# Norms two and three split by column halves, the row scale moved behind the products

**Trace summary.** The page is one execution under the profiler, slowest core; times in us unless marked ns, Lnnn a source line. Parts: engine busy times, 40 slices in busy tenths (PEclk is TensorE's granted clock), DMA queues, the critical chain, the costliest instruction groups (busy, mean ns, idle before and its releaser), DMA issues.

```text
span 1349.6 us, 17717 instructions
## 1 busy us (share of the span) xinstructions
PE 1304.4 (97%) x6582; PEld 1047.9 (78%) x6586; DVE 1059.4 (78%) x929; ACT 850.9 (63%) x740; POOL 6.5 (0%) x43
## 2 busy tenths in 40 slices
PE   6999999998999999999999999999999999999996
PEld 5989999987877888667888866788876678887664
DVE  5775454456867997889988788998878899987886
ACT  5343333343637676778776677777767787666774
POOL 0000000000000000000000000000000000000000
PEclk9999999999998999999999999999999999999999
DMA  9745555554039998999999899999989999998991
GB/s 327 231 162 176 187 187 187 188 187 153 20 120 394 393 367 315 377 393 394 394 394 393 314 392 394 395 394 394 375 313 395 395 393 394 394 387 314 393 394 54
DMA packets 194222, 419.18 MB, mean 311 GB/s; under 512 B 8544, under 2 KB 40800, under 8 KB 194144
## 3 DMA queue, kind: packets, MB, share of 16 engines
q1 hardware_dynamic: 193136, 415.83, 83.7%
q10 hardware_dynamic: 1008, 2.24, 0.5%
HBM read 416.99 MB, written 1.05 MB: 310 GB/s over the span
## 4 chain that ended last, share of the span: by engine, by line
PE 91%; DVE 6%; issue 2%; ACT 1%; DMA 0%; DVEq 0%; ACTq 0%
PE bank L1361 56%; PE bank L1666 20%; PE bank L1683 6%; DVE low L998 2%; PE bank L1739 2%; PE bank L1697 1%; PE bank L1658 1%; DVE low L826 1%; PE bank L1535 1%; PE bank L1370 1%; PE bank L1745 1%; PE bank L1642 1%; PE bank L1746 1%; PE bank L1556 0%; DVE newton L846 0%
## 5 line engine op out<-in xcount | busy, mean ns | idle before, releaser
L998 DVE TENSOR_TENSOR low<-ring,w_hi 128x2048 fp32r<-128x2048 f32 x312 | 702.3, 2287 | 75.3 <-ACT w_hi L630 74.2
L630 ACT CAST w_hi<-ring 128x2048 fp32r<-128x2048 f32 x312 | 586.5, 1910 | 108.9 <-PE bank L1361 95.0
L1361 PE MATMUL bank<-w_hi,gT_hi 128*128 128x512 f32 x448 | 179.2, 400 | 0.0
L1361 PE MATMUL bank<-low,gT_hi 128*128 128x512 f32 x448 | 176.7, 394 | 0.0
L1361 PE MATMUL bank<-w_hi,gT_lo 128*128 128x512 f32 x448 | 176.6, 394 | 0.0
L1361 PE MATMUL bank<-xT_hi,w_hi 128*128 128x256 f32 (+1 forms) x512 | 143.1, 280 | 0.0
L1361 PE MATMUL bank<-xT_hi,low 128*128 128x256 f32 (+1 forms) x512 | 143.0, 279 | 0.0
L1361 PE MATMUL bank<-xT_lo,w_hi 128*128 128x256 f32 (+1 forms) x512 | 142.9, 279 | 0.0
L826 DVE TENSOR_TENSOR low<-ring,w_hi 128x2048 fp32r<-128x2048 f32 x56 | 126.3, 2287 | 20.3 <-ACT w_hi L546 20.2
L1666 PE MATMUL bank<-w_hi,gT_hi 128*128 128x512 f32 x352 | 141.0, 401 | 0.0
L1666 PE MATMUL bank<-low,gT_hi 128*128 128x512 f32 x352 | 138.7, 394 | 0.0
(11 more groups left out here) (248 smaller groups left out, 1708.5 us busy)
## 6 DMA issues: line engine op xcount, KB each, us to landing
ring<-in_od_exp_wg SPq DMA_DIRECT2D x112, 1024.0 KB, 10.4
ring<-in_od_exp_wu SPq DMA_DIRECT2D x112, 1024.0 KB, 11.2
ring<-in_od_exp_wd SPq DMA_DIRECT2D x112, 1024.0 KB, 11.2
ring<-in_ev_ffn_wg SPq DMA_DIRECT2D x11, 1024.0 KB, 5.2
ring<-in_ev_ffn_wu SPq DMA_DIRECT2D x11, 1024.0 KB, 5.1
ring<-in_ev_ffn_wd SPq DMA_DIRECT2D x11, 1024.0 KB, 4.8
ring<-in_ev_w_in SPq DMA_DIRECT2D x10, 1024.0 KB, 10.4
ring<-in_od_w_qkv SPq DMA_DIRECT2D x5, 1024.0 KB, 5.1
```

Of the source, the lines that this page charges most:

```text
L630: nc.scalar.copy(w_hi[:, (FRONT + i) % SPLITS, :], ring[q % RING][:]).then_inc(hi_ready, 1)
L998: nc.vector.tensor_tensor(low[q % RING][:], ring[q % RING][:], w_hi[:, (FRONT + i) % SPLITS, :].bitcast(F32), ALU.subtract).then_inc(lo_re ...
L1361: ins = mm(dst, fixed, moving, start=start and i == 0, stop=stop and i == 2)
```

**Starting point.**

| What | Value |
|---|---|
| median of three runs | 1353.22 us |
| time of the profiled execution, its span | 1351.32 us, 1349.6 us |
| TensorE (PE) busy | 1304.4 us, 97% |
| VectorE (DVE) busy | 1059.4 us, 78% |
| ScalarE (ACT) busy | 850.9 us, 63% |
| chain that ended last | PE 91%, DVE 6%, issue 2%, ACT 1% |
| mean granted TensorE clock | 0.991 |
| HBM | 417 MB read, 310 GB/s over the span |

**Computes.**

```python
def rms_norm(x, g):
    xf = x.astype(jnp.float32)
    y = xf * lax.rsqrt(jnp.mean(xf * xf, axis=-1, keepdims=True) + EPS)
    return (y * g.astype(jnp.float32)).astype(x.dtype)

def swiglu(x, wg, wu, wd):
    return (jax.nn.silu(x @ wg) * (x @ wu)) @ wd

# layer 0 (even)
h = h + conv_gmlp_mixer(rms_norm(h, ev_norm1_g[i]), ...)   # ends in a 1024 x 1024 product
h = h + swiglu(rms_norm(h, ev_norm2_g[i]), ev_ffn_wg[i], ev_ffn_wu[i], ev_ffn_wd[i])   # 1024 -> 2816 -> 1024
# layer 1 (odd)
h = h + swa_sink_attention(rms_norm(h, od_norm1_g[i]), positions, od_w_qkv[i], od_b_qkv[i], ...)
h = h + moe_swiglu(rms_norm(h, od_norm2_g[i]), ...)        # top 2 of 8 experts, 1024 -> 3584 -> 1024
out = rms_norm(h, final_norm_g)
```

**Patch.** Norms two and three go by column halves (k tiles 0 to 3, then 4 to 7) for both token tiles at once. `xn` becomes `h` times the gain alone, without the row scale `rstd`; the scale is applied to results. In the feed-forward the gate product is multiplied by a copy of `rstd` spread along the columns (`rb`, made by two small TensorE products of ones with a diagonal), and the up product's scale is applied when the branch is added to `h`. In q, k, v the scale is applied with the bias. The mixer's last products and the feed-forward's last products are ordered by column half, the first gate and up pieces are taken as two halves of k for all 256 tokens, and the first q piece now comes ahead of the k, v piece. One ScalarE and one VectorE split per norm move to another place.

```diff
--- before.py
+++ after.py
@@ -362,6 +367,8 @@
 
     ACC = (2, 3, 6, 7)
     NORM_BANKS = (0, 1, 4, 5)
+    HALF_BANKS = ((0, 1), (4, 5))
+    KV_BANKS, Q0_BANKS, Q1_BANKS = (0, 1), (2, 6), (3, 7)
...
+        def square_part(n, half, a):
+
+            i = 2 * half + a
+            act.wait_ge(h_added, 4 * (n - 1) + i + 1)
+            act.wait_ge(sq_ready, TT + 4 * (n - 1) + i)
+            nc.scalar.activation(f_g[:].rearrange("p c t -> p (c t)"), h[:, a, N * half:N * half + N], ACT.Square,
+                                 accum_out=ssq_half[:, a, half:half + 1]).then_inc(sq_ready, 1)
+
+        def turned_hi_half(n, half):
+
+            for a in range(TT):
+                act.wait_ge(norm_t, 4 * n + 2 * half + a + 1)
+                nc.scalar.copy(xT_hi[:, 4 * half:4 * half + 4, P * a:P * a + P],
+                               bank[HALF_BANKS[half][a]][:].rearrange("p (k t) -> p k t", k=4)).then_inc(xT_hi_ready, 1)
@@ -563,20 +582,18 @@
 
         def norm(n, p0):
 
-            norm_square(n, 0)
-            if n:
-                split_hi(p0)
-            turned_hi(4 * n, 0, NORM_BANKS)
-            split_hi(p0 + 1)
-            norm_square(n, 1)
-            turned_hi(4 * n, 1, NORM_BANKS)
-            split_hi(p0 + 2)
-
-
-        norm_square(0, 0)
+            for half in range(2):
+                for a in range(TT):
+                    square_part(n, half, a)
+                if half == 0:
+                    split_hi(p0 + 2)
+                turned_hi_half(n, half)
@@ -865,27 +881,44 @@
                 nc.vector.tensor_tensor(xT_lo[:, 4 * i:4 * i + 4, c], bank[banks[2 * a + i]][:].rearrange("p (k t) -> p k t", k=4),
                                         xT_hi[:, 4 * i:4 * i + 4, c].bitcast(F32), ALU.subtract).then_inc(xT_lo_ready, 1)
 
-        def norm(n, last, p0):
-
-            add_to_h(n - 1, last, ACC, 0)
-            norm_scale(n, 0)
-            split_lo(p0)
-            turned_lo(4 * n, 0, NORM_BANKS)
-            add_to_h(n - 1, last, ACC, 1)
+        def turned_lo_half(n, half):
+
+            for a in range(TT):
+                dve.wait_ge(xT_hi_ready, 4 * n + 2 * half + a + 1)
+                k, c = slice(4 * half, 4 * half + 4), slice(P * a, P * a + P)
+                nc.vector.tensor_tensor(xT_lo[:, k, c], bank[HALF_BANKS[half][a]][:].rearrange("p (k t) -> p k t", k=4),
+                                        xT_hi[:, k, c].bitcast(F32), ALU.subtract).then_inc(xT_lo_ready, 1)
+
+        def add_to_h(n, half, a, last, scale=None):
+
+            i = 2 * half + a
+            if i == 3:
+                dve.wait_ge(piece_used, last + 1)
+            else:
+                dve.wait_ge(acc_done, 3 * (n - 1) + i + 1)
+            c, acc = slice(N * half, N * half + N), bank[ACC[2 * a + half]]
+            if scale is None:
+                nc.vector.tensor_tensor(h[:, a, c], h[:, a, c], acc[:], ALU.add).then_inc(h_added, 1)
+            else:
+                nc.vector.scalar_tensor_tensor(out=h[:, a, c], in0=acc[:], scalar=scale[:, a:a + 1], in1=h[:, a, c],
+                                               op0=ALU.mult, op1=ALU.add).then_inc(h_added, 1)
+            dve.wait_ge(h_added, 4 * (n - 1) + i + 1)
+            nc.vector.tensor_tensor(xn[:, a, c], h[:, a, c], gain[n % 2][:, c], ALU.mult).then_inc(xn_ready, 1)
+
+        def norm(n, last, p0, scale=None):
+
+            dve.wait_ge(ld_gain[n % 2], 16 * (n // 2 + 1))
+            for a in range(TT):
+                add_to_h(n, 0, a, last, scale)
             split_lo(p0 + 1)
-            norm_scale(n, 1)
-            turned_lo(4 * n, 1, NORM_BANKS)
-            split_lo(p0 + 2)
-
-        def add_to_h(n, last, banks, a):
-
-            for half in range(2):
-                if (a, half) == (1, 1):
-                    dve.wait_ge(piece_used, last + 1)
-                else:
-                    dve.wait_ge(acc_done, 3 * n + 2 * a + half + 1)
-                hs = h[:, a, N * half:N * half + N]
-                nc.vector.tensor_tensor(hs, hs, bank[banks[2 * a + half]][:], ALU.add).then_inc(h_added, 1)
+            turned_lo_half(n, 0)
+            for a in range(TT):
+                add_to_h(n, 1, a, last, scale)
+            turned_lo_half(n, 1)
+            dve.wait_ge(sq_ready, TT + 4 * n)
+            then(nc.vector.tensor_tensor(ssq[:], ssq_half[:, :, 0], ssq_half[:, :, 1], ALU.add))
+            then(nc.vector.tensor_scalar(neg_var[:], ssq[:], -1.0 / D, -EPS, ALU.mult, ALU.add))
+            rsqrt((0, 1))
...
+        split_lo(FFN0)
 
 
         norm(1, FFN0 - 1, FFN0)
+        for a in range(TT):
+            nc.vector.tensor_scalar(diag[:, a, :], ident[:], rstd[:, a:a + 1], None, ALU.mult).then_inc(diag_ready, 1)
         for u in range(FU):
             g, up, d = ffn_pieces(u)
+            split_lo(up + 1)
+            if u == 0:
+                dve.wait_ge(spread_done, 1)
+                nc.vector.tensor_copy(rb[:], bank[7][:, 0:T]).then_inc(rb_ready, 1)
+                dve.wait_ge(rb_ready, 1)
+            dve.wait_ge(piece_used, g + 1)
+            nc.vector.tensor_tensor(f_g[:], bank[(0, 4)[u % 2]][:].rearrange("p (c t) -> p c t", c=2),
...
-            c0, w, b0 = ((NQ * HD, 2 * NKV * HD, 0), (0, N, 2), (N, N, 6))[c]
+            c0, w, b = ((NQ * HD, 2 * NKV * HD, KV_BANKS), (0, N, Q0_BANKS), (N, N, Q1_BANKS))[c]
             if a == 0:
                 dve.wait_ge(qkv_done, c + 1)
             else:
-                dve.wait_ge(piece_used, (QKV0 + 1, QKV0 + 3, QKV0 + 5)[c])
-            nc.vector.tensor_tensor(qkv[:, a, c0:c0 + w], bank[b0 + a][:, 0:w], b_qkv[:, c0:c0 + w],
-                                    ALU.add).then_inc(qkv_ready, 1)
+                dve.wait_ge(piece_used, (QKV0 + 2, QKV0 + 3, QKV0 + 5)[c])
+            nc.vector.scalar_tensor_tensor(out=qkv[:, a, c0:c0 + w], in0=bank[b[a]][:, 0:w], scalar=rstd[:, a:a + 1],
+                                           in1=b_qkv[:, c0:c0 + w], op0=ALU.mult, op1=ALU.add).then_inc(qkv_ready, 1)
 
         def rotate(a):
 
...
-        def rows_product(p, kts, xh, xl, banks, first, last, tiles=(0, 1)):
+        def turn_half(n, half):
+
+            for a in range(TT):
+                pe.wait_ge(xn_ready, 4 * n + 2 * half + a + 1)
+                for k in range(4):
+                    ins = nc.tensor.transpose(bank[HALF_BANKS[half][a]][:, P * k:P * k + P],
+                                              xn[:, a, N * half + P * k:N * half + P * k + P], ident[:])
+                ins.then_inc(norm_t, 1)
+
+        def rows_part(p, kts, xh, xl, half, first, last, tiles=(0, 1)):
 
             pe.wait_ge(lo_ready, p + 1)
             for a in tiles:
+                for kk, k in enumerate(kts):
+                    c = slice(N * half, N * half + N)
+                    ins = mm3(bank[ACC[2 * a + half]][:], True, (hi(p, 2)[:, kk, c], lo(p, 2)[:, kk, c]),
+                              (xh[:, k, P * a:P * a + P], xl[:, k, P * a:P * a + P]), first and kk == 0, last and kk == 1)
+                if (a, half) == (1, 1):
+                    ins.then_inc(piece_used, 1)
+                elif last:
+                    ins.then_inc(acc_done, 1)
...
+        def columns_part(p, dst, half):
+
+            pe.wait_ge(lo_ready, p + 1)
+            for c in range(2):
+                for k in range(4 * half, 4 * half + 4):
+                    for i, (w, t) in enumerate(((hi(p, KT), xT_hi), (hi(p, KT), xT_lo), (lo(p, KT), xT_hi))):
+                        ins = mm(dst[:, T * c:T * c + T], w[:, k, P * c:P * c + P], t[:, k, :],
+                                 start=half + c + k + i == 0, stop=k == KT - 1 and i == 2, skip_group_check=True)
+            if half:
+                ins.then_inc(piece_used, 1)
...
-        def columns_product(p, dst, tiles=None):
+                                  (xh[:, k, P * a:P * a + P], xl[:, k, P * a:P * a + P]), first and kk == 0, False)
...
-            t0, t1 = (0, T) if tiles is None else (P * tiles[0], P * tiles[0] + P)
             for c in range(2):
                 for k in range(KT):
-                    ins = mm3(dst[:, T * c + t0:T * c + t1], False,
+                    ins = mm3(dst[:, T * c:T * c + T], False,
                               (hi(p, KT)[:, k, P * c:P * c + P], lo(p, KT)[:, k, P * c:P * c + P]),
-                              (xT_hi[:, k, t0:t1], xT_lo[:, k, t0:t1]), k == 0, k == KT - 1)
-            if tiles != (0,):
-                ins.then_inc(piece_used, 1)
-
-        def tokens_product(p, k0, nk, w, banks, tiles=(0, 1), signal=None):
+                              (xT_hi[:, k, :], xT_lo[:, k, :]), k == 0, k == KT - 1)
+            ins.then_inc(piece_used, 1)
@@ -1453,60 +1524,76 @@
         for c in range(2):
             columns_product(B0 + c, bank[c])
 
-        def mixer_out(i, tiles=(0, 1)):
-            rows_product(WOUT0 + i, OUT_KT[2 * i:2 * i + 2], yT_hi, yT_lo, ACC, i == 0, i == 3, tiles)
+        def mixer_out(i, half):
```

(205 more changed lines are left out.)

**Outcome.** The edit saved 1.3% of the run time.

The changed kernel took 1333.12 us in the median of four runs (1332.12 to 1334.32), the kernel before 1351.21 us in four runs of the same comparison. The ratio is 0.9866, with a 95% interval of 0.9842 to 0.989: 18.1 us faster. The two profiled spans (first to last instruction of the profiled execution) differ by 17.0 us (1349.6 and 1332.6 us), and the table says where.

What follows compares the result with a forecast made beforehand. The prediction took TensorE to bound the front, with the experts starting when it ends. Savings of 8.6 us at the feed-forward's start and 5.0 us at the third norm, 13.6 rounded to 14 us, gave 1339.2 us, range 1335.5 to 1344.5.

Steps and rivals of the forecast that it cites:

- Feed-forward start: First gate and up products: 192 matmuls in 20.0 us become 96 in about 11.4 us; net 8.6 us saved.
- the spacing of the narrow matmuls: Feed-forward's start before the change: 128-column matmuls run at 48 in 5.00 us, 0.104 us each.
- The two small products that spread the row scale along the columns: Feed-forward's start: the two added spreading products on TensorE, put at a cost of 0.8 us.
- The short wait of the second norm: Second norm, near 106 us: TensorE loses a short wait of about 0.8 us.
- Third norm: Between 295 and 310 us: 4.7 us idle and a low clock; inverse root leaves the chain, 5.0 us saved.
- The 0.8 us of idle time left in the forecast: Third norm: products left for the other half nearly cover add, gain product and split; 0.8 us idle stays.
- The low clock: Third norm: the last 5 us are granted 0.66 of the clock, worth at most another 1.7 us.
- what the front saves reaches the end: The experts start when the front ends, so the front's saving should reach the kernel's end.
- strongest case against the change: Delayed inverse root and scale ahead of the gate's activation stall PE, some 14 us, ending near 1358 us; slower 0.02.

**Why the prediction had the direction right and the saving too small.**

**The main cause is the width of 192 matmuls.** The feed-forward's first gate and up pieces streamed 128 columns a matmul before and 256 after, which halves their number at almost the same time for each: 0.112 us against 0.120 us. The matmuls of this stretch fell from 21.6 to 11.5 us, which is 10.1 of the 17.0 us between the profiled spans. With only the narrow matmuls put back into the changed kernel, this stretch of TensorE grew by 10.0 us (12.64 to 22.65 us) and the kernel stood at 0.9961 of before, for 0.9866 with the wide ones. With the 256 tokens cut into 192 and 64 columns, matmuls of both kinds started 0.11 us apart. Whether the loading of the weights or another fixed cost of each matmul sets that pace is not shown.

**What makes the width affordable is that TensorE does not wait for the norm, by the order in halves of k together with the late row scale.** With only the wide matmuls put into the kernel before, TensorE waited 7.6 us for the norm of the second token tile, and its granted clock fell to half during the wait and stayed there for some 10 us: the ratio was 1.0013 (1.0 to 1.0027), no gain. In the changed kernel k tiles 0 to 3 of all 256 tokens are there first, and TensorE waits for nothing in this stretch. How much of this the order gives and how much the late scale, no run separates at this norm.

**The mis-sized terms.** The forecast saved 14 us: 8.6 us at the feed-forward's start and 5.0 us at the third norm, 13.6 us, rounded up. The spans differ by 17.0 us and the medians by 18.1 us.

- Feed-forward start: 8.6 us net was forecast, 10.8 us measured. The mechanism was right; the failed step, and the largest mis-sized term, is the spacing of the narrow matmuls, put at 0.104 us by dividing a 5.00 us window by its count of 48. The count takes in every matmul that touches the window, those that run across its edge too, and each lasts 0.27 us while they start 0.11 us apart. First start to next kind's start gives 144 matmuls in 16.12 us, 0.112 us each. This error is 1.5 us in 192 matmuls. The two small products that spread the row scale along the columns were put at 0.8 us and took 0.36 us; shorter transposes gave 0.3 us that were not counted. The short wait of the second norm, put at 0.8 us, was 0.82 us and went.
- Third norm: 5.0 us was forecast, 6.5 us measured. The 0.8 us of idle time left in the forecast did not appear, and all 4.7 us of idle time around this norm went. The low clock was named in the forecast as worth at most 1.7 us and, with 3.9 us of idle time, entered the 5.0 us with 1.1 us; it cost 1.5 us (transposes 1.62 us for 0.79 us, and 12 products 3.51 us for 2.84 us, the mean of their 2.80 and 2.88 us after). The last 0.3 us are not split further.
- Base: the forecast was taken from 1353.22 us, a median of three. With a fourth run the median became 1351.21 us, which puts the measured time another 2.0 us below the forecast. On the old base the measured saving would have ended at 1335.1 us, still just below the range's 1335.5 us.

**The third norm's gain has two halves.** With its norm and order as before in the changed kernel, the stretch from the last feed-forward products to the end of q, k, v took 48.56 us; with the scale alone moved behind the products 44.80 us; with the order by halves as well 41.62 us. So 3.8 us come from taking the square and the inverse root off the path to the transposes, and 3.2 us from the order. Of the 3.8 us, 1.4 us is the half clock, which did not follow the shorter waits in that trace. Each figure is from one trace, and the old form of this stretch took 46.95 to 48.56 us in three, so the halves are good to some 1.5 us.

**What held.** The forecast expected that what the front saves reaches the end. From the end of q, k, v on, the kernel takes 1015.0 us after and 1015.1 us before, in code that took 1012.3 to 1016.7 us over all the traces. The forecast's strongest case against the change was that the delayed inverse root holds up VectorE's split for the second q piece and that the late scale delays the gate, with some 14 us of new waits and an end near 1358 us. Neither stall came: TensorE's one wait from 80 to 318 us is 0.2 us for the split of the last q piece, and it waited 0.2 us for a split before too. The sum of that case was off as well, since 14 us of waits on the forecast 1339.2 us end at 1353 us.

**What to carry to other kernels.**

Where a norm stands between two matmul stages and its row scale can be applied to the product's result, cut it by contraction tiles for all rows, not by row tiles: the next stage can then start on half of k at full width. Count matmuls, not columns, when a product is cut into narrow ones to fill a wait; here each cost 0.11 us whether it streamed 64, 128 or 192 columns. Read a spacing from start to start, not from a window's count. A wait taken away may be worth more than its length when the clock falls behind it.

**What the runs showed of the hardware.**

- With a 128 x 128 load of rounded float32 weights ahead of each, matmuls of one kind start 0.112 us apart at 64, 128 and 192 columns and 0.12 us apart at 256. The Trainium skill, "TensorE: Matmul & The Clock Gate", section "LDWEIGHTS (loading the stationary operand)", puts a weight load at its number of columns divided by 1.2, in ns; for 128 columns that is an estimate of 107 ns, and the 0.112 us of these traces lies 5 ns above it.
- The granted clock fell to 0.50, the lower of the two levels (1.2 of 2.4 GHz), within a wait of 6.2 us. It read 0.50 to 0.52 behind waits of 2.1 and then 2.6 or 2.8 us, with about 3 us of products between, and stayed at 1.00 behind 1.6 and 1.0 us with as much between. In one more trace of the old third norm it read 0.55 right behind the first wait of 2.1 us, so the same code does not always lose the clock at the same place. The Trainium skill, "TensorE: Matmul & The Clock Gate", section "HAM oscillation — how this bites in real kernels", says that waits between stretches of matmuls can drop TensorE to its lower clock; the traces with the longer waits agree.
